# FFN gate and up with both halves of the rows in one 512-column product

### Which function is being tuned?

```python
def swiglu(x, w_gate, w_up, w_down):
    return (jax.nn.silu(x @ w_gate) * (x @ w_up)) @ w_down

...
        if layer % 2 == 0:
            ...
            h = rms_norm(x, ev_norm_ffn[i])
            x = x + swiglu(h, ev_ffn_w_gate[i], ev_ffn_w_up[i], ev_ffn_w_down[i])
```

### What does the change do?

The two halves of the rows become one tile, `hT_both`, at the same address. From step 2 on, the gate (and the up, but for the last step) is made by `features_twice`: under each high weight tile both halves pass in one 512-column product, high rows into the left half of a bank and low rows into the right; then the low weight tile with the high rows is added to the left half. A gate takes banks 4 and 5, an up banks 6 and 7. VectorE copies the right halves to SBUF and adds the left ones (`both_summed`) before it scales or multiplies.

```diff
+def gate_twice(step):
+    return step >= 2
+
+def up_twice(step):
+    return 2 <= step < FFS - 1
...
-        hT_hi = at("hT_hi", [P, KD, SEQ], A_H, F32R)
-        hT_lo = at("hT_lo", [P, KD, SEQ], A_H + 2048, F32R)
+        hT_both = at("hT_both", [P, 2, KD, SEQ], A_H, F32R)
+        hT_hi, hT_lo = hT_both[:, 0, :, :], hT_both[:, 1, :, :]
...
+            def features_twice(banks):
+
+                w_hi, w_lo, lo_at = take(KD, 256)
+                for k in range(KD):
+                    for m in range(2):
+                        mm(banks[m][:, :].rearrange("p (s t) -> p s t", s=2), w_hi[:, k, m * P:(m + 1) * P], hT_both[:, :, k, :], start=k == 0, stop=False)
+                pe.wait_ge(lo_ready, lo_at)
+                for m in range(2):
+                    for k in range(KD):
+                        last = mm(banks[m][:, 0:SEQ], w_lo[:, k, m * P:(m + 1) * P], hT_hi[:, k, :], start=False, stop=k == KD - 1)
+                last.then_inc(multiplied, 1)
...
             for step in range(FFS):
-                if step >= 2:
-                    pe.wait_ge(hid_made, step - 1)
-                features_major(1, B[4 + 2 * (step % 2)])
-                if step == 1:
-                    pe.wait_ge(row_ready, 1)
-                features_major(1, B[5 + 2 * (step % 2)])
+                if step < 2:
+                    features_major(1, B[4 + 2 * step])
+                    if step == 1:
+                        pe.wait_ge(row_ready, 1)
+                    features_major(1, B[5 + 2 * step])
+                else:
+                    pe.wait_ge(*((hid_made, 1) if step == 2 else (gate_scaled, step)))
+                    features_twice((B[4], B[5]))
+                    pe.wait_ge(hid_made, step)
+                    if up_twice(step):
+                        features_twice((B[6], B[7]))
+                    else:
+                        features_major(1, B[6])
...
+            def both_summed(out, banks):
+
+                for m in range(2):
+                    last = V.tensor_copy(out[:, m, :], banks[m][:, SEQ:2 * SEQ])
+                chain(last)
+                for m in range(2):
+                    last = V.tensor_tensor(out[:, m, :], banks[m][:, 0:SEQ], out[:, m, :], ALU.add)
+                chain(last)
...
-                by_rstd(silu0[:, step % 2, :].rearrange("p (m t) -> p m t", m=2), B[4 + 2 * (step % 2)]).then_inc(gate_scaled, 1)
-                dve.wait_ge(silu_ready, step + 1)
+                gated = silu0[:, step % 2, :].rearrange("p (m t) -> p m t", m=2)
+                if gate_twice(step):
+                    both_summed(gated, (B[4], B[5]))
+                    V.tensor_tensor(gated, gated, rstd_row[:, :].unsqueeze(1).broadcast_to([P, 2, SEQ]), ALU.mult).then_inc(gate_scaled, 1)
+                else:
+                    by_rstd(gated, B[4 + 2 * step]).then_inc(gate_scaled, 1)
                 dve.wait_ge(multiplied, gate + 2)
...
-                V.tensor_tensor(hid0[:, step % 2, :], silu0[:, step % 2, :], B[5 + 2 * (step % 2)][:, :], ALU.mult).then_inc(hid_made, 1)
+                if up_twice(step):
+                    both_summed(hid0[:, step % 2, :].rearrange("p (m t) -> p m t", m=2), (B[6], B[7]))
+                    dve.wait_ge(silu_ready, step + 1)
+                    V.tensor_tensor(hid0[:, step % 2, :], silu0[:, step % 2, :], hid0[:, step % 2, :], ALU.mult).then_inc(hid_made, 1)
+                else:
+                    dve.wait_ge(silu_ready, step + 1)
+                    V.tensor_tensor(hid0[:, step % 2, :], silu0[:, step % 2, :], B[5 + 2 * step if step < 2 else 6][:, :], ALU.mult).then_inc(hid_made, 1)
```

### Where does the old version spend its time?

The page is one execution under the profiler, slowest core; times in us unless marked ns, Lnnn a source line. Parts: engine busy times, 40 slices in busy tenths (PEclk is TensorE's granted clock), DMA queues, the critical chain, the costliest instruction groups (busy, mean ns, idle before and its releaser), DMA issues.

```text
span 1362.7 us, 18574 instructions
## 1 busy us (share of the span) xinstructions
PE 1337.4 (98%) x6806; PEld 1135.3 (83%) x6806; DVE 1092.1 (80%) x879; ACT 928.7 (68%) x833; POOL 62.3 (5%) x73
## 2 busy tenths in 40 slices
PE   7999999999999999999999999999999999999997
PEld 6789999979878888888888888888888888888886
DVE  5555555677469889888988988898898889889897
ACT  7554444465557778777777877877777777777775
POOL 1000100000121000000000000000000000000000
PEclk9999999999889999999999999999999999999999
DMA  9337755543349999999999999999999999999993
GB/s 371 108 124 254 246 188 186 185 155 124 132 162 379 395 397 369 391 387 352 396 373 395 364 387 385 363 396 387 373 368 388 387 355 398 376 392 367 394 395 120
DMA packets 193514, 431.33 MB, mean 317 GB/s; under 512 B 7104, under 2 KB 36928, under 8 KB 193344
## 3 DMA queue, kind: packets, MB, share of 16 engines
q1 hardware_dynamic: 189552, 416.60, 83.2%
q0 software_dynamic: 3632, 13.11, 2.4%
q10 hardware_dynamic: 288, 1.05, 0.2%
HBM read 422.34 MB, written 8.39 MB: 316 GB/s over the span
## 4 chain that ended last, share of the span: by engine, by line
PE 96%; DVE 3%; ACT 1%; DMA 0%; issue 0%; DVEq 0%; ACTq 0%
PE bank L1026 15%; PE bank L1033 15%; PE bank L1029 15%; PE bank L1057 7%; PE bank L1062 7%; PE bank L1067 7%; PE bank L701 4%; PE bank L707 4%; PE bank L704 4%; PE bank L723 2%; PE bank L729 2%; PE bank L717 2%; PE bank L1075 2%; DVE dw_lo L1406 1%; PE bank L793 1%; PE bank L686 1%
## 5 line engine op out<-in xcount | busy, mean ns | idle before, releaser
L1772 DVE TENSOR_TENSOR wlo<-raw,whi 128x2048 fp32r<-128x2048 f32 x286 | 653.0, 2291 | 84.6 <-ACT whi L1342 83.0
L1342 ACT ACTIVATE whi<-raw 128x2048 fp32r<-128x2048 f32 x286 | 548.1, 1919 | 137.6 <-PE bank L1033 73.1
L1026 PE MATMUL bank<-whi,xe_hi 128*128 128x512 f32 x896 | 244.7, 395 | 0.0
L1033 PE MATMUL bank<-whi,xe_lo 128*128 128x512 f32 x896 | 240.1, 390 | 0.0
L1029 PE MATMUL bank<-wlo,xe_hi 128*128 128x512 f32 x896 | 239.8, 389 | 0.0
L1029 PEld LDWEIGHTS bank<-wlo,xe_hi 128*128 128x128 f32 x896 | 168.2, 188 | 35.7
L1033 PEld LDWEIGHTS bank<-whi,xe_lo 128*128 128x128 f32 x896 | 168.2, 188 | 35.4
L1026 PEld LDWEIGHTS bank<-whi,xe_hi 128*128 128x128 f32 x896 | 164.6, 188 | 31.7
L1057 PE MATMUL bank<-whi,ht_hi 128*128 128x512 f32 x444 | 121.1, 394 | 0.0
L1062 PE MATMUL bank<-wlo,ht_hi 128*128 128x512 f32 x444 | 118.8, 389 | 0.0
L1067 PE MATMUL bank<-whi,ht_lo 128*128 128x512 f32 x444 | 118.8, 389 | 0.0
(11 more groups left out here) (327 smaller groups left out, 1279.5 us busy)
## 6 DMA issues: line engine op xcount, KB each, us to landing
raw<-in_od_moe_w_up SPq DMA_DIRECT2D x104, 1024.0 KB, 8.1
raw<-in_od_moe_w_down SPq DMA_DIRECT2D x96, 1024.0 KB, 7.5
raw<-in_od_moe_w_gate SPq DMA_DIRECT2D x88, 1024.0 KB, 7.7
raw_more<-in_od_moe_w_gate SPq DMA_DIRECT2D x24, 1024.0 KB, 7.5
raw_more<-in_od_moe_w_down SPq DMA_DIRECT2D x16, 1024.0 KB, 8.3
raw<-in_ev_ffn_w_gate SPq DMA_DIRECT2D x11, 1024.0 KB, 5.3
raw<-in_ev_ffn_w_up SPq DMA_DIRECT2D x11, 1024.0 KB, 5.6
raw<-in_ev_ffn_w_down SPq DMA_DIRECT2D x11, 1024.0 KB, 4.9
```

The costliest lines, as they stand in the source:

```text
L1026: mm(bank[:, :], xe_hi[:, 4 * half + k, :], hi[:, k * 512:(k + 1) * 512], start=half + k == 0, stop=False)
L1033: last = mm(bank[:, :], xe_lo[:, 4 * half + k, :], hi[:, k * 512:(k + 1) * 512], start=False, stop=4 * half + k == KD - 1)
L1342: A(whi[:, n % SPLIT, :], raw_of(U_DENSE + n), ACT.Copy).then_inc(hi_ready, 1)
L1772: V.tensor_tensor(wlo[:, n % SPLIT, :], raw_of(U_DENSE + n), whi[:, n % SPLIT, :].bitcast(F32), ALU.subtract).then_inc(lo_ready, 1)
```

### What were the times without the change?

| what | value |
|---|---|
| time, median of 3 runs | 1361.18 us (1361.17 to 1364.66) |
| the profiled execution's own time | 1364.55 us |
| its span | 1362.7 us |
| TensorE (PE) busy | 1337.4 us, 98% |
| VectorE (DVE) busy | 1092.1 us, 80% |
| ScalarE (ACT) busy | 928.7 us, 68% |
| chain that ended last | PE 96%, DVE 3%, ACT 1% |
| HBM read | 422.34 MB |

### Faster or slower?

New time over old: 0.9976, so close to no change.

| what | before | after |
|---|---|---|
| time, median of 20 runs | 1361.41 us | 1358.17 us |
| the profiled execution's own time | 1364.55 us | 1357.83 us |
| its span | 1362.7 us | 1355.9 us |
| TensorE products | 6806 | 6534 |
| TensorE busy | 1337.4 us | 1330.9 us |

The ratio after to before is 0.9976, with a 95% interval of 0.9969 to 0.9983: faster by 0.24%, about 3.2 us. The times of each kernel fall into two groups some 3.3 us apart (before, 13 of 20 runs near 1361.24 us and 7 near 1364.54; after, 11 near 1357.67 and 9 near 1360.89), and group against group the gain is 3.6 us. The two profiled spans lie 6.8 us apart, in the main because the execution profiled before had a stretch of half TensorE clock in the odd mixer that the one profiled after had not; it is told of at the end, and the FFN is free of it in both.

A forecast was written before the change was run, and what follows sets the result against it. The prediction took TensorE, busy without a gap in the dense FFN, as the bound: 0.21 us saved for each of 17 gates and ups, 3.6 us, so 1361.2 - 3.6 = 1357.6 us, range 1354.0 to 1361.5.

The forecast's parts named there:

- The pitch: Dense FFN products: distance of starts, 120 ns at 256 columns, 227 ns at 512; saves 0.21 us per gate or up, 3.6 us.
- The sentence that about 13 ns of each product does not depend on its width: Dense FFN products on TensorE: twice the columns costs 107 ns more, so about 13 ns of each product is fixed.
- no cost to the end: Widened FFN steps: VectorE's added 3.2 us in a 17 us step fits its about 7 us idle; no new TensorE wait.
- The feared other side: Eight widened FFN steps: VectorE's longer chain delays low weight halves about 1 us each, giving about 1366 us; slower had 0.06.
- The earlier start: Experts after the FFN: TensorE busy 100.00 of 100.00 us, so starting 3.6 us earlier should move the end as much.

### Why was the prediction nearly right?

The main cause: in the dense FFN, TensorE is busy without a gap (30.00 of 30.00 us, before and after), and each product of 256 or 512 columns costs about 13 ns beyond what its columns take (119 and 226 ns, so 107 ns for 256 columns). Passing both halves of the rows under one weight tile in a 512-column product leaves the columns as they were and takes away 272 products; 272 x 13 ns = 3.5 us. The FFN shrank by 3.52 us and the median by 3.24 us (0.24%). With each wide product split into two of 256 columns and the banks, waits and VectorE work of the change in place, the FFN took 176.57 us against 176.62 us before the change and 173.10 us with it: the whole gain is in the width. Each product here has a weight load of its own, so 272 weight loads went with the products (6806 to 6534 of each); no run parts the two, and the 13 ns may belong to either.

- The pitch. The prediction took 120 ns for a 256-column and 227 ns for a 512-column product from the distances of starts, and 0.21 us for each of 17 gates and ups. The wide products came 226 ns apart, and a gate or up took 5.53 to 5.57 us instead of 5.76: 0.23 and 0.19 us. With the gates alone widened the FFN gained 1.97 us, 56% of the gain for 53% of the products. Listed durations (283 ns, 390 ns) would have misled: three of the short against one long and one short are 849 against 673 ns, 176 ns for a tile where the true gain is 13.
- The Trainium skill, "TensorE: Matmul & The Clock Gate", section "Back-to-back issue gap", gives a full-clock gap of N/2.4 + 2.5 ns for an isolated product of N columns. By its fixed part the saving would be an estimated 272 x 2.5 ns = 0.7 us. The products of this stream, each with a weight load, came 226 ns apart at 512 columns and 119 ns at 256, about 13 ns above N/2.4, and the measured 3.52 us decides.
- The sentence that about 13 ns of each product does not depend on its width holds where it was used and not as a rule. Products of 416 columns in the first projection come four in 0.75 us, 188 ns each, which is 173 + 14 ns. But with each 256-column product under the low weights made as two of 128 columns, these came 110 ns apart where the sentence gives 67, and the FFN took 28.75 us more than with the change. The forecast did not use that width.
- VectorE. The prediction estimated 0.4 us for each copy or sum of 256 columns and no cost to the end. They took 0.42 us, VectorE went from 16.80 to 23.09 busy of 30 us, and TensorE stayed busy for all 30.00 us. With copies and sums left out the FFN took the same 173.10 us. The feared other side, low halves of the weights that come late by about 1 us a step, did not occur: TensorE had no wait for them in the widened steps.
- The earlier start reached the end. The experts' rate did not change (458 products in 100 us in both), and the median fell by 3.24 us for the 3.52 us gained; the interval of the ratio, 2.3 to 4.2 us, holds both.

### What carries over to other kernels?

Where one engine is busy without a gap, count its instructions as well as their columns: here, from 256 to 512 columns, a product paid 13 ns on top, so fewer, wider products of the same columns save count times that part, and the distance of starts in a dense stretch prices them, not the listed durations. The work added to VectorE was free here, as VectorE had been waiting for TensorE; that is tested by leaving the work out, which left the FFN at 173.10 us. A fit through two widths serves between them and not below: the kernel with 128-column products under the low weights has 6806 products, as many as the kernel before, and the same columns, and its FFN took 201.85 us instead of 176.62.

### What did the runs show of the hardware?

A 128-column product of this type, each with a weight load of its own, costs 110 ns, against 119 ns for 256 columns; halving the width gave almost nothing back. Products of 8 columns stand in the PE timeline after, at a granted clock of 1.00:

```profile
376.76 1.85 PE L768 MATMUL bank<-router,hT 128*128 128x8 f32 x16
378.47 1.17 PE L739 MATMUL bank<-dw_hi,mix_hi 128*128 128x512 f32 x4
```

Sixteen of them, each with a 128x128 weight load, take 1.71 us, 107 ns each, which 8 columns do not account for. So a product with its weight load can cost about 107 ns whatever its columns, and that alone would make the 110 ns. But the 8-column products are of plain float32, those of the FFN of the type that the split parts have (fp32r), so a slower pass of narrow products of that type is not excluded. The Trainium skill, "TensorE: Matmul & The Clock Gate", section "LDWEIGHTS (loading the stationary operand)", gives columns / 1.2 ns for a weight load, an estimated 107 ns for 128 columns. The measured 107 and 110 ns are close to it; that it is the load and not another part of the product that takes them is not shown, as no run here leaves the load out.

TensorE's granted clock fell towards its lower level (1.2 of 2.4 GHz) in the same work in one execution and not in another. Windows before, in the odd mixer:

```profile
340.00:355.00 15.00, 14.03 (x119) 13.56 (x117) 6.37 (x10) 10.17 (x26) 1.72 (x2) 1.00 0.01 2
355.00:365.00 10.00, 9.93 (x46) 8.79 (x47) 8.13 (x5) 4.78 (x4) 4.12 (x3) 0.66 0.28 74
```

The same windows after:

```profile
340.00:355.00 15.00, 13.97 (x120) 13.49 (x119) 7.38 (x9) 12.22 (x26) 3.54 (x3) 1.00 0.01 2
355.00:365.00 10.00, 10.00 (x53) 8.50 (x53) 5.77 (x4) 2.61 (x2) 2.33 (x2) 1.00 0.65 201
```

PE timeline before, the ends of that stretch:

```profile
355.07 4.66 PE L793 MATMUL bank<-vv,PT_odd 128*128 128x64 f32 x32 [0.69 <-ACT PT_odd L1192]
...
370.15 1.04 PE L801 MATMUL bank<-cst,att 128*128 128x128 f32 x8
```

PE timeline after:

```profile
352.08 3.79 PE L815 MATMUL bank<-vv,PT_odd 128*128 128x64 f32 x32 [0.69 <-ACT PT_odd L1221]
...
363.97 1.03 PE L823 MATMUL bank<-cst,att 128*128 128x128 f32 x8
```

In both, TensorE waited 0.69 us for ScalarE and went on with 64-column products, so this alone does not tell the two executions apart. From those products to the transposes behind the first output products took 370.15 - 355.07 = 15.08 us before and 363.97 - 352.08 = 11.89 us after: 3.19 us, as much as the change is worth. In the kernel with each wide product split into two of 256 columns, the same happened at 70 to 75 us, in the even mixer (0.50 granted), and not in the odd one; there the stretch took 9.62 us against 6.45 us with the change. So one pair of profiles cannot be read by its spans; the same stretch in each, at full clock, can.
